# Four projection strips instead of three beside the first modulation of a two-layer decoder step

## The diff under test

Q's strip of head 0 becomes the fourth strip of the first stage. There is no third pair of banks: Q and K write the two spare banks in turn, each block as a group of its own, and VectorE adds each block's partial sums up in SBUF (`sums`, 128 x 2 x 2 x 320 floats, in the place of tiles used later). TensorE's next K or Q block waits on `part_out` for that. K's and Q's rotation reads `sums`. In the last quarter the order is K, Q, V, V. The `raw` loads among the extra blocks are now those of G's first strip, and the lap of four blocks that held Q is gone; ScalarE's `finish_v(0)` and `finish_v(1)` stand in the lap of G, after its third and fourth split. Extra blocks 5 and 6 land in buffers 0 and 1 instead of 7 and 8.

```diff
--- before.py
+++ after.py
@@ -58,9 +58,9 @@
 PRE_STRIPS, PRE_SLOTS = 8, 9
 PRE_BLOCKS = 8 * PRE_STRIPS
 EXTRA = DC
-PRE_SLOT = [b % PRE_SLOTS for b in range(PRE_BLOCKS)] + [2, 3, 4, 5, 6, 7, 8, 2, 3, 4, 5, 6, 2, 3, 4, 5]
-FIRST_STRIPS, SPARE = 3, 2
-FIRST = [(j, k) for k in range(4) for j in range(FIRST_STRIPS)]
+PRE_SLOT = [b % PRE_SLOTS for b in range(PRE_BLOCKS)] + [2, 3, 4, 5, 6, 0, 1, 2, 3, 4, 5, 6, 2, 3, 4, 5]
+FIRST_STRIPS, SPARE = 4, 2
+FIRST = [(j, k) for k in range(3) for j in range(4)] + [(j, 3) for j in (2, 3, 0, 1)]
 FF_STEPS = DFF // 512
 GROUPS, HEAD_GROUPS, MOD_PRE = 20, 6, 2 * PRE_STRIPS
 BEFORE_FF = HEAD_GROUPS + 1
@@ -160,7 +160,7 @@
 
 
     head, none = [1] * 4 + [0] * 2, [0] * 2
-    strips = [0] * (FIRST_STRIPS + 3) + (head + none) * (HEAD_GROUPS - 1) + none * 4 * (H - HEAD_GROUPS) + none
+    strips = [0] * 6 + (head + none) * (HEAD_GROUPS - 1) + none * 4 * (H - HEAD_GROUPS) + none
     strips += none * 2 * (1 + 3 * FF_STEPS)
     place, owed = 0, 0
     gemms, adas = [], [None] * (PRE_BLOCKS + EXTRA)
@@ -223,6 +223,8 @@
 
         rot = sb("rot", [P, 2, T])
         y = rot
+        with ExitStack() as under:
+            sums = under.enter_context(nc.sbuf_tensor("sb_first_sums", [P, 2, 2, T], F32))
         y_hi = sb("y_hi", [P, 4, T], F32R)
         y_lo = sb("y_lo", [P, 4, T], F32R)
         sample_tmp = sb("sample_tmp", [P, 2, 2, NS * TS])
@@ -305,6 +307,7 @@
         eight_in = [sem(f"eight_in{e}") for e in range(EIGHT_SLOTS)]
         pre_copied, pre_folded, group_mod = sem("pre_copied"), sem("pre_folded"), sem("group_mod")
         const_in, rows_in, x_in, c_in = sem("const_in"), sem("rows_in"), sem("x_in"), sem("c_in")
+        part_out = sem("part_out")
         c_silu, rows_turned, x_turned = sem("c_silu"), sem("rows_turned"), sem("x_turned")
         pool_set, cs_ready = sem("pool_set"), sem("cs_ready")
         dve_step = sem("dve_step")
@@ -414,7 +417,7 @@
             def load_first(g):
 
                 j, k = FIRST[g]
-                load_block(block_of(w_in, 512 * k, (VCOL, VCOL + BN, KCOL)[j]))
+                load_block(block_of(w_in, 512 * k, (VCOL, VCOL + BN, KCOL, QCOL)[j]))
 
             for b in range(PRE_BLOCKS):
                 load_pre(b)
@@ -424,9 +427,10 @@
             for n in range(EXTRA):
                 load_pre(PRE_BLOCKS + n)
                 if n in (3, 7, 10, 13):
-                    load_block(block_of(w_in, 512 * (3, 7, 10, 13).index(n), QCOL))
+                    load_block(block_of(w_in, 512 * (3, 7, 10, 13).index(n), GCOL))
             C.n["ada"] = PRE_BLOCKS + EXTRA
-            load_k16(w_in, [GCOL, GCOL + BN])
+            for k in range(4):
+                load_block(block_of(w_in, 512 * k, GCOL + BN))
             head(1, True)
             for h in range(2, H - 1):
                 head(h, True)
@@ -798,7 +802,7 @@
                 copy_pre(2 * q), copy_pre(2 * q + 1)
                 split()
                 first_group(q)
-                split(), split()
+                split(), split(), split()
                 if q == 1:
                     act.dma_start(table[:, C_COS:], a["table"][:, C_COS:]).then_inc(const_in, 16)
             act.wait_ge(const_in, 16)
@@ -863,8 +867,7 @@
                     lap({3: [lambda: finish_gate(1)]})
                 C.n["head"] += 1
 
-            lap({1: [lambda: finish_v(0)], 2: [lambda: finish_v(1)]}, blocks=4)
-            lap({7: [lambda: finish_gate(0)]})
+            lap({2: [lambda: finish_v(0)], 3: [lambda: finish_v(1)], 7: [lambda: finish_gate(0)]})
             C.n["head"] += 1
             head(second=True)
             for h in range(2, H):
@@ -1171,20 +1174,42 @@
             dve.wait_ge(n_rb, 1)
             for q in range(4):
                 times_rstd(q)
+            def add_part(i):
+
+                q, m = divmod(i, 2)
+                dve.wait_ge(gemm_done, FIRST.index((2 + m, q)) + 1)
+                for c in range(2):
+                    if q == 0:
+                        last = V.tensor_copy(sums[:, m, c, :], spare[c])
+                    else:
+                        last = V.tensor_tensor(sums[:, m, c, :], sums[:, m, c, :], spare[c], ALU.add)
+                last.then_inc(part_out, 1)
+
             for q in range(4):
-                mod_pre(2 * q), mod_pre(2 * q + 1)
+                mod_pre(2 * q)
+                if q:
+                    add_part(2 * q - 2)
+                if q in (1, 2):
+                    add_part(2 * q - 1)
+                mod_pre(2 * q + 1)
                 first_group(q)
                 split()
+                if q == 3:
+                    add_part(5)
                 first_low(q)
-                split(), split()
+                split(), split(), split()
+            add_part(6), add_part(7)
             dve.wait_ge(const_in, 16)
 
 
             def rotate(j, to, to_s, factor, decayed, back=-LOOK):
-                src = spare if j == 0 and C.n["head"] == 0 else [pair[j][:, m, 0:T] for m in range(2)]
+                src = [(pair[j] if C.n["head"] else sums[:, j])[:, m, 0:T] for m in range(2)]
 
                 caught_up()
-                dve.wait_ge(gemm_done, C("gemm", back))
+                if C.n["head"]:
+                    dve.wait_ge(gemm_done, C("gemm", back))
+                else:
+                    dve.wait_ge(part_out, 8)
                 if j == 0 and C.n["head"] == 1:
                     take_group(pair[0][:, 0, T:])
                 for half, (f0, f1, op) in enumerate(((cos, sin, ALU.subtract), (sin, cos, ALU.add))):
@@ -1327,8 +1352,7 @@
                         update(s + 1)
                 split()
 
-            lap({2: [finish_k]}, blocks=4)
-            lap({3: [finish_q]})
+            lap({0: [finish_k], 3: [finish_q]})
             C.n["head"] += 1
             head(out_before=False)
             for h in range(2, H):
@@ -1646,9 +1670,15 @@
             def first_gemm(n):
 
                 j, k = FIRST[n]
-                if k == 0 and j != SPARE:
+                pe_.wait_ge(h_ready, k + 1)
+                if j >= SPARE:
+                    if n > SPARE:
+                        pe_.wait_ge(part_out, 2 * k + j - SPARE)
+                    gemm(range(4 * k, 4 * k + 4), True, True, p=SPARE)
+                    C.n["strip"] -= int(k < 3)
+                    return
+                if k == 0:
                     pe_.wait_ge(pair_free[j], 4)
-                pe_.wait_ge(h_ready, k + 1)
                 gemm(range(4 * k, 4 * k + 4), k == 0, k == 3, p=j)
 
             pe_.wait_ge(ident_in, 16)
@@ -1681,7 +1711,7 @@
                 if s == 6:
                     spread_rstd()
             fold_at = {8 * n + 8: n for n in range(8)}
-            gemm_at = {19: 0, 23: 1, 27: 2, 36: 3, 39: 4, 43: 5, 52: 6, 55: 7}
+            gemm_at = {19: 0, 22: 1, 25: 2, 29: 3, 36: 4, 39: 5, 42: 6, 45: 7, 52: 8, 55: 9, 58: 10}
             for b in range(12, PRE_BLOCKS):
                 pre_block(b)
                 if b == 13:
@@ -1691,11 +1721,11 @@
                 if b in gemm_at:
                     first_gemm(gemm_at[b])
             fold_pre(7)
-            first_gemm(8)
+            first_gemm(11)
             extra_block(0), extra_block(1), extra_block(2)
-            for n in range(9, 4 * FIRST_STRIPS):
+            for n in range(12, 16):
                 first_gemm(n)
-                for k in range(3 * n - 24, 3 * n - 21):
+                for k in range(3 * n - 33, min(3 * n - 30, 12)):
                     extra_block(k)
 
 
@@ -1819,12 +1849,12 @@
                     out_lap()
                 C.n["head"] += 1
 
-            for k in range(4):
-                gemm(range(4 * k, 4 * k + 4), k == 0, k == 3)
-                if k < 2:
-                    extra_block(12 + 2 * k), extra_block(13 + 2 * k)
+            for j in range(2):
+                for k in range(4):
+                    gemm(range(4 * k, 4 * k + 4), k == 0, k == 3)
+                    if j == 0 and k < 2:
+                        extra_block(12 + 2 * k), extra_block(13 + 2 * k)
             C.n["ada"] = PRE_BLOCKS + EXTRA
-            lap16()
             C.n["head"] += 1
             head(free=False)
             for h in range(2, H):
```

## The program it belongs to

```python
mod = cs @ ada_w[i] + ada_b[i]
sh1, sc1, g1, sh2, sc2, g2 = jnp.split(mod, N_ADA, axis=-1)
h = rmsnorm(x, norm_mix_g[i]) * (1.0 + sc1[:, None]) + sh1[:, None]
...
proj = h @ w_in
q, k, v, g = jnp.split(proj, [...], axis=-1)
...
q = rope(q.reshape(B, T, RET_HEADS, RET_DK), pos)
k = rope(k.reshape(B, T, RET_HEADS, RET_DK), pos) * (RET_DK ** -0.5)
```

## The kernel as it stood

| | us |
|---|---|
| median of 3 runs | 3333.95 |
| the profiled execution | 3339.98 |
| its span | 3338.2 |
| TensorE busy over the span | 3263.1 (98%) |
| TensorE busy in 0 to 20 us | 9.30 of 20 |
| TensorE busy in 40 to 60 us, granted clock | 14.53 of 20, 0.66 |
| TensorE busy in 100 to 120 us, granted clock | 17.68 of 20, 0.74 |
| TensorE busy in 120 to 140 us, granted clock | 17.85 of 20, 1.00 |
| VectorE busy over the span | 1706.9 (51%) |
| ScalarE busy over the span | 1071.8 (32%) |

### One profiled run, no edit

How to read it: one execution, slowest core, us unless ns; L and a number is a source line. 1 busy time by engine, 2 the same in 40 slices (tenths; PEclk the granted TensorE clock), 3 DMA queues, 4 the chain that set the end, 5 groups by cost and what they waited for, 6 DMA issues and landing times.

```text
span 3338.2 us, 54638 instructions
## 1 busy us (share of the span) xinstructions
PE 3263.1 (98%) x23675; PEld 3064.6 (92%) x23675; DVE 1706.9 (51%) x2656; ACT 1071.8 (32%) x1272; POOL 125.9 (4%) x168
## 2 busy tenths in 40 slices
PE   7999999999999989999999999998999999999999
PEld 5798898988999868999999999998899999999998
DVE  3336464554746665444444444446745555555555
ACT  2232323323233223233333323225333333333334
POOL 0000000000000010000000000002000000000001
PEclk8999999999999999999999999998899999999999
DMA  9966867768657576777667776663344444444443
GB/s 341 360 225 198 276 209 252 248 214 276 215 180 223 205 269 232 249 245 251 241 232 253 244 254 237 237 227 104 98 148 152 151 147 151 152 148 149 152 150 109
DMA packets 508338, 701.17 MB, mean 210 GB/s; under 512 B 22429, under 2 KB 428382, under 8 KB 507769
## 3 DMA queue, kind: packets, MB, share of 16 engines
q1 hardware_dynamic: 486464, 619.27, 55.0%
q0 software_dynamic: 20544, 75.02, 7.0%
q10 hardware_dynamic: 1090, 3.39, 0.3%
HBM read 656.11 MB, written 41.48 MB: 209 GB/s over the span
## 4 chain that ended last, share of the span: by engine, by line
PE 93%; DVE 3%; DMA 3%; ACT 1%; issue 0%; POOL 0%; ACTq 0%; SPq 0%; DVEq 0%; POOLq 0%
PE pair L1493 81%; PE adab L1506 4%; PE m L1472 1%; PE m L1765 1%; DMA sb_raw<-in_ada_w 1%; DMA sb_h_under<-in_ada_w 1%; PE m L1729 1%; PE adab L1611 1%; DVE sb_big L1292 1%; DVE sb_w_lo L963 0%; PE pair L1472 0%; PE m L1971 0%; PE m L1791 0%; PE m L1709 0%; DMA sb_raw<-in_ret_w_in 0%
## 5 line engine op out<-in xcount | busy, mean ns | idle before, releaser
L963 DVE TENSOR_TENSOR sb_w_lo<-sb_raw,sb_w_hi 128x1024 fp32r<-128x1024 f32 x792 | 966.4, 1223 | 1149.1 <-ACT sb_w_hi L652 1143.0
L652 ACT ACTIVATE sb_w_hi<-sb_raw 128x1024 fp32r<-128x1024 f32 x792 | 838.5, 1061 | 1864.5 <-PE pair L1493 1630.6
L1493 PE MATMUL pair<-sb_h_hi,sb_w_hi 128*128 128x320 f32 x4448 | 1035.3, 314 | 16.4 <-DVE sb_h_lo L1058 7.4
L1493 PE MATMUL pair<-sb_h_lo,sb_w_hi 128*128 128x320 f32 x4448 | 1018.5, 310 | 0.0
L1493 PE MATMUL pair<-sb_h_hi,sb_w_lo 128*128 128x320 f32 x4448 | 1018.2, 310 | 0.0
L1493 PEld LDWEIGHTS pair<-sb_h_hi,sb_w_hi 128*128 128x128 f32 x4448 | 746.7, 189 | 47.7 <-issue 40.6
L1493 PEld LDWEIGHTS pair<-sb_h_lo,sb_w_hi 128*128 128x128 f32 x4448 | 749.4, 189 | 0.0
L1493 PEld LDWEIGHTS pair<-sb_h_hi,sb_w_lo 128*128 128x128 f32 x4448 | 748.2, 189 | 0.0
L1493 PE MATMUL pair<-sb_y_hi,sb_w_hi 128*128 128x320 f32 x1840 | 424.2, 312 | 2.9 <-DVE sb_y_lo L1280 2.9
L1493 PE MATMUL pair<-sb_y_lo,sb_w_hi 128*128 128x320 f32 x1840 | 419.2, 309 | 0.0
L1493 PE MATMUL pair<-sb_y_hi,sb_w_lo 128*128 128x320 f32 x1840 | 419.1, 309 | 0.0
(11 more groups left out here) (294 smaller groups left out, 1542.1 us busy)
## 6 DMA issues: line engine op xcount, KB each, us to landing
sb_raw<-in_ffn_w_in SPq DMA_DIRECT2D x352, 512.0 KB, 3.5
sb_raw<-in_ret_w_in SPq DMA_DIRECT2D x192, 512.0 KB, 6.0
sb_raw<-in_ffn_w_out SPq DMA_DIRECT2D x176, 512.0 KB, 3.4
sb_big<-in_ada_w SPq DMA_DIRECT2D x161, 512.0 KB, 4.6
sb_raw<-in_ada_w SPq DMA_DIRECT2D x80, 512.0 KB, 5.1
sb_big<-in_state_ret POOLq DMA_DIRECT2D x32, 1024.0 KB, 8.2
sb_raw<-in_ret_w_out SPq DMA_DIRECT2D x64, 512.0 KB, 4.1
out_state_ret_sample<-sb_big POOLq DMA_DIRECT2D x32, 1024.0 KB, 5.9
```

Of the source, the lines that this page charges most:

```text
L652: A(w_hi[s][:, :, :], raw[slot][:, :, :], ACT.Copy).then_inc(hi_done, 1)
L963: V.tensor_tensor(w_lo[s][:, :, :], raw[slot][:, :, :], w_hi[s][:, :, :].bitcast(F32), ALU.subtract)\
L1493: ins = MM(to[m], w[s][:, k, P * m:P * m + P], x[:, c, :], start=first and k == 0 and n == 0, stop=last and k == BK - 1 and n == 2)
```

## Timing with the edit

The edit hardly moved the run time (+0.25%).

The changed kernel takes 3342.09 us (median of 9 runs, 3338.24 to 3345.77) against 3333.21 us (9 runs, 3331.23 to 3337.2): ratio 1.0025, 95% interval 1.0017 to 1.0033. It is 8.9 us slower by the medians, by its interval between 5.7 and 11.0 us; the forecast was 3332.5 us.

The account below looks back on a forecast made before the run. Transfers were taken to bound the kernel up to 160 us; 14.9 us of TensorE removed against 5.8 us of transfer added would win 9 us, nearly used up by G's wait and ada blocks: 3332.5 us, range 3325.5 to 3338.5.

Parts of the forecast that it names:

- the transfers bounded the stage before the change: First stage, up to 160 us: transfers, not TensorE, bound the kernel; 366 GB/s from 140 to 160 us, 1.45 us a block.
- that they would bound it after it as well, with TensorE's new work in the gaps: First stage after the change: four added blocks cost only their transfer, 5.8 us, against 14.9 us of TensorE removed behind it.
- that the queue would go on behind the last pre block: Queue ahead of G: G's fourth block lies eight transfers behind 147.1 us, so 158.7 us, or 161.6 us with the state load.
- G waits for V: Between V and G: G's first block waits for the fourth G block's split and V's rounding, starting near 164.0 us.
- the other side: Wait ahead of G and denser matmuls starve the queue and lower the clock: 3342 us; slower by over 0.2%: 0.14.
- VectorE's copies and sums have room: First stage: VectorE has room for its sixteen added short copies and sums.
- what happens here stays: Behind the stage TensorE is busy all the time, so time won or lost in the stage stays in the total.
- the first state load costs its 2.9 us more: The first 1 MB state load, released at the 13th block, falls into the saturated stretch, delaying G's fourth block by 2.9 us.

## Afterwards

### Why the prediction was wrong

Two stretches are spoken of here: the front, from the first matmul on the first quarter of h to the first V matmul on the third quarter, and the tail, from there to the end of the last block of G's two strips. A block is 24 matmuls, 3.72 us of TensorE at full clock.

**What the main cause was.** In front and tail together TensorE is as busy as before (132.4 us both times) and idle 7.4 us more (17.3 for 9.9 us). The two Q blocks that moved into the front made it 7.6 us longer, all of their own time. The tail, which had two blocks less, got 0.3 us shorter instead of 7.4: the transfer queue stopped for 5 us on a full ring, so that TensorE waited 4.0 us for an ada block, and G had to wait 2.3 us for V; a slow block followed each. With G's first transfers issued later and two ada blocks put into the wait for V, the tail fell from 86.2 to 79.4 us; with Q's two blocks moved behind the fold as well, to 77.9 us, and the kernel's median from 3342.1 to 3332.6 us.

**Right: the transfers bounded the stage before the change.** They ran at 351 and 367 GB/s from 50 to 100 and from 100 to 150 us, and of TensorE's 7.1 us idle in the front 6.4 us were waits for them.

**Wrong: that they would bound it after it as well, with TensorE's new work in the gaps.** This is the step that failed. The forecast gave a block moved into the stage 1.45 us of transfer and put TensorE's own time for it at nothing. After the change TensorE waits for no transfer in the front at all. TensorE works in program order: it comes a block later to the fold that the next shift and scale wait for, and while VectorE and ScalarE then make the next quarter of h, it stands at that quarter's first matmul, for 3.7 us until 84.33 us and for 4.0 us until 116.20 us. With 22 of the 24 matmuls of each of the two Q blocks left out, the front lost 4.0 of its added 7.6 us, which is what this step left out; the other 3.6 us come with the transfers, put at 2.9. The device time of that kernel did not follow: its median was 3342.17 us, so this share rests on the trace. Nor was it the place of the two blocks alone: with them moved behind the fold the front was still 63.6 us, as TensorE then waited 6.4 us for transfers. The landed ada blocks behind that first matmul keep their buffers, and the queue paused from 83.1 to 91.1 us (before, from 82.8 to 85.4 us), but no wait in the front shows that this cost anything there.

**Wrong: that the queue would go on behind the last pre block.** The forecast counted blocks at 1.45 us up to the transfer of G's fourth. But the ring of four raw buffers now holds exactly one quarter's blocks, so the next transfer waits for a split that waits for the last shift and scale. The queue stood from 134.4 to 139.4 us, and took the ada blocks behind it along. Issuing G's first two transfers later, which left a stop of 2.2 us, made the tail 3.8 us shorter. G's fourth block was forecast to land at 161.6 us; its transfer was issued only at 158.24 us and took 9.0 us, so it landed at about 167.2 us.

**Right in kind, late in time: G waits for V.** It was foreseen that G's first block waits for ScalarE's fourth split, its rounding and VectorE's subtraction, 2.36 us; measured were 2.31 us. But it was hung on the landing of G's fourth block alone. The split started at 167.82 us, 0.09 us after the last V block had ended: it writes the split buffer that this block reads, so that it can't start earlier, whatever the transfers do. G started at 170.04 us and not at 164.0. The ada blocks that follow it were counted right, at 2 us.

**Named, and given too little weight: the other side.** Three slow starts and 2 us of lost transfer were put at 3342 us, and this is the measured time, but not by that sum. The tail has three slow blocks, 5.31, 5.24 and 5.28 us; it had one before the change too, the third quarter's first block with 6.34 us, so that the net cost was 2.2 us of busy time and not 7.9. TensorE's waits for transfers in the tail rose from 2.1 to 4.0 us, about as named; its wait for V and the front's 7.6 us were not in this sum. That it gave the measured number is in part luck.

**Right: VectorE's copies and sums have room.** The pair ahead of the last quarter's low part costs 0.89 us in the chain; nothing else of them delays TensorE. All three edits leave them in, and the loss is gone.

**Right, as far as the medians show it: what happens here stays.** G's end moved by 8.1 us and the median by 8.9.

**Not tried:** whether the first state load costs its 2.9 us more; no run moves it alone. The forecast had it fall newly into the saturated stretch. The traces have it at 146.89 us after the change and at 153.42 us before, and before the change the transfers ran at 366 GB/s there already (140 to 160 us), so the term may have been counted without need.

### What to carry to other kernels

Free time on an engine inside a transfer-bound stage is not free for any work: here 7.4 us of matmuls put beside 7.1 us of idle time made the front 7.6 us longer. An engine that works in order holds up whatever stands behind the new work, here the fold that the next quarter of h needs. Before filling such a gap, ask of each ring too how many transfers are out between two of its releases: a ring of four that served three blocks a round had the one spare that kept the queue moving, and with four a round the queue stopped for 5 us. The Trainium skill, "Perfetto Trace Analysis", section "Optimization Strategy", says that a gap that repeats on the engine that should be busy can mean too little memory for the next tile's buffers. Here TensorE's waits of 3.7 and 4.0 us at the start of the second and the third quarter repeat in this way, but what ends them is the arithmetic on h, not a buffer.

When the accumulators change hands, put independent work between the last writer and the next user. Two ada blocks there worked 1.0 us of the 2.3 us off, and the block behind them was no longer slow.

### What was not expected of the hardware

The clock's share, and how little the length of a wait says of it. A block of 24 matmuls takes 3.72 us. As the first one after a wait it took 5.28 us (after 2.3 us, for V), 5.31 us (after 4.0 us, for h) and 6.16 us (after 3.7 us, for h); with an ada block between, 5.24 us (after 4.0 us, for a transfer). But in the kernel with G's transfers issued later the same wait of 2.3 us for V was followed by a block of 3.75 us, and one of 1.9 us for a transfer, a little earlier, by one of 5.26 us. With the waits in the tail shorter its granted clock was 1.00 (the three edits together) against 0.94. So a wait here often cost 1.5 to 2.4 us more than it lasted; what decides whether it does is open.
